# Trainium2: three transposes of a mixer step moved from TensorE to DMAs, and a log-sigmoid's sum taken inside the scan

**Profile.** How to read it: one execution, slowest core, us unless ns; L and a number is a source line. 1 busy time by engine, 2 the same in 40 slices (tenths; PEclk the granted TensorE clock), 3 DMA queues, 4 the chain that set the end, 5 groups by cost and what they waited for, 6 DMA issues and landing times.

```text
span 2665.9 us, 50651 instructions; the slowest of 8 cores (2657.8 to 2665.9 us)
## 1 busy us (share of the span) xinstructions
PE 2371.7 (89%) x14231; PEld 1174.0 (44%) x14486; DVE 1897.8 (71%) x3864; ACT 1514.2 (57%) x3257; POOL 1125.8 (42%) x1542
## 2 busy tenths in 40 slices
PE   1677878999999999999999995699999999999997
PEld 1233344445454545444554543344444444444443
DVE  3556755777777777777777775587787878788785
ACT  1535635666666666666666664364554646455562
POOL 2111114444444434443444433245555555555554
PEclk9788999999999999999999997799999999999999
DMA  9878311432431111110000007232111110201101
GB/s 172 145 130 148 87 48 48 76 57 58 76 63 49 34 40 49 49 41 17 33 33 33 20 30 215 76 100 80 44 55 65 45 64 32 80 30 67 48 32 48
DMA packets 75537, 174.37 MB, mean 65 GB/s; under 512 B 7465, under 2 KB 44841, under 8 KB 74578
## 3 DMA queue, kind: packets, MB, share of 16 engines
q1 hardware_dynamic: 48274, 128.10, 14.5%
q0 software_dynamic: 26992, 43.03, 11.7%
HBM read 180.03 MB, written 51.40 MB: 87 GB/s over the span
## 4 chain that ended last, share of the span: by engine, by line
PE 59%; DVE 15%; issue 9%; ACT 8%; DMA 5%; POOL 2%; DVEq 1%; ACTq 0%; another core or an unknown queue 0%; SPq 0%; POOLq 0%
PE bank L996 20%; PE bank L802 15%; PE bank L1008 11%; ACT P L1029 2%; DVE mrow L1558 2%; DVE bank L1553 2%; DMA w_ga<-w_ada 2%; ACT sq L1029 2%; DVE ya L1634 2%; ACT L1029 2%; PE bank L743 1%; DVE stats L1416 1%; PE bank L905 1%; PE bank L823 1%; DMA s_rows<-rowb 1%
## 5 line engine op out<-in xcount | busy, mean ns | idle before, releaser
L996 PE MATMUL bank<-h2T,w_up 128*128 128x512 bf16 x2759 | 609.9, 380 | 25.7 <-DVE acc L1750 16.0
L996 PEld LDWEIGHTS bank<-h2T,w_up 128*128 128x128 bf16 x2816 | 275.0, 98 | 358.7 <-issue 31.0
L1008 PE MATMUL bank<-w_down_sb,fbuf 128*128 128x512 bf16 x1376 | 305.0, 379 | 1.8
L1029 ACT ACTIVATE acc<-bank,cb,cw 128x512 f32<-128x512 f32 x352 | 272.1, 778 | 41.7 <-POOL fbuf L1967 40.7
L1827 POOL TENSOR_TENSOR rn<-mv,small 128x1 f32<-128x1 f32 x162 | 34.1, 210 | 609.6 <-DVE mv L1421 608.7
L1747 DVE SCALAR_TENSOR_TENSOR acc<-bank,cw,acc 128x511 f32<-128x511 f32 x352 | 261.4, 743 | 42.0 <-ACT acc L1029 33.3
L1750 DVE SCALAR_TENSOR_TENSOR acc<-bank,cw,acc 128x510 f32<-128x510 f32 x352 | 263.3, 748 | 37.7 <-DVE acc L1747 1.4
L1967 POOL TENSOR_TENSOR fbuf<-acc,acc 128x512 bf16<-128x512 f32 x176 | 223.9, 1272 | 29.5 <-ACT acc L1029 25.8
L1008 PEld LDWEIGHTS bank<-w_down_sb,fbuf 128*128 128x128 bf16 x1408 | 136.9, 98 | 161.5 <-issue 0.6
L1553 DVE COPY_PREDICATED bank<-cst,bank 128x256 f32<-128x256 int32 x264 | 110.9, 420 | 109.6 <-PE bank L905 109.4
L1029 ACT ACTIVATE halo<-bank 128x2 f32<-128x2 f32 x352 | 60.1, 171 | 219.6 <-PE bank L996 157.9
(11 more groups left out here) (251 smaller groups left out, 4788.5 us busy)
## 6 DMA issues: line engine op xcount, KB each, us to landing
xr<-x_main SPq DMA_DIRECT2D x33, 512.0 KB, 4.6
s_x<-xr SPq DMA_DIRECT2D x33, 512.0 KB, 3.5
xa<-s_x SPq DMA_DIRECT2D x33, 512.0 KB, 3.5
xb<-s_x SPq DMA_DIRECT2D x32, 512.0 KB, 3.4
out<-xb SPq DMA_DIRECT2D x32, 512.0 KB, 2.6
xr<-x_pre SPq DMA_DIRECT2D x31, 512.0 KB, 7.8
s_up<-w_up POOLq DMA_DIRECT2D x8, 1408.0 KB, 16.2
w_up<-s_up SPq DMA_DIRECT2D x11, 1024.0 KB, 9.4
```

The costliest lines, as they stand in the source:

```text
L996: m = te.matmul(bk[:, :], lhsT=w_up[c // 4][:, kc, (c % 4) * 128:(c % 4 + 1) * 128], rhs=h2T[:, kc, :], start=(kc == 0), stop=(kc == KC - 1))
L1008: m = te.matmul(bk[:, :], lhsT=fbuf[:, kk, s * 128:(s + 1) * 128], rhs=w_down[:, kk, half * 512:(half + 1) * 512], start=(kk == 0), stop=( ...
L1029: ac.activation(out=out, in_=in_, func=func, **kw).then_inc(s.sem, s.up(*event))
```

**Old kernel.**

- time, median of 3: 2666.35 us (2664.82 to 2668.27)
- profiled execution: its time, its span: 2667.69 us, 2665.9 us
- spans of the cores: 2657.8 to 2665.9 us
- busy: TensorE, VectorE, ScalarE, GpSimd: 2371.7 (89%), 1897.8 (71%), 1514.2 (57%), 1125.8 us (42%)
- chain that ended last: TensorE 59%, VectorE 15%, issue 9%, ScalarE 8%, DMA 5%, GpSimd 2%
- mean DMA rate: 65 GB/s; hardware queue 14.5% of 16 engines' span
- a load of one x tile, 512 KB: 4.6 us from issue to landing (median)

**Task.**

```python
def layer(x, c):                                   # D = 1024
    shift1, scale1, gate1, shift2, scale2, gate2 = split(silu(c) @ w_ada + b_ada)
    h = layer_norm(x) * (1 + scale1) + shift1
    qa, ka, va, ra, lra, qb, kb, vb, gates = split(h @ w_in)
    log_a = log_sigmoid(lra @ gla_w_lr + gla_b_lr) / 16
    # linear attention, 4 heads of 128 (keys) and 256 (values):
    #   S_t = diag(exp(log_a_t)) S_{t-1} + k_t^T v_t ;  o_t = q_t S_t   (in chunks)
    y_a = rms_norm(gla_chunked(qa, ka, va, log_a)) * silu(ra)
    # sliding attention: window 128, 16 query heads of 64, 2 key heads, sinks, partial rotary
    y_b = swa_with_sinks(partial_rope(qb), partial_rope(kb), vb, sinks)
    g_a, g_b = split(gates)
    y = sigmoid(g_a) * y_a + sigmoid(g_b) * y_b
    x = layer_norm(alpha * x + gate1 * (y @ w_o)) * ln1_g + ln1_b
    h2 = layer_norm(x) * (1 + scale2) + shift2
    u = conv_b + causal_conv3(h2 @ w_up, conv_w)   # 1024 -> 2 x 2816
    f = gelu(u_gate) * u_val
    return layer_norm(alpha * x + gate2 * (f @ w_down)) * ln2_g + ln2_b
```

**Modification.** In the mixers the transposes of qtm, of xn (from the second tile on) and of qm and km are issued as transposing DMAs on the SyncE queue, from SBUF to SBUF; TensorE's units and ScalarE's copies of them are gone. Normed x now lands untransformed in hT, and ScalarE and VectorE apply scale1 and shift1 there, in place, four 128 x 128 blocks each as before. qm and km lie in one tile, so that one DMA turns both, and queries and keys change places in kqT.

In the state pass log_sigmoid(z) = min(z, 0) - ln(1 + exp(-|z|)). Before, VectorE formed the difference in one instruction, and the scan summed it. Now ScalarE writes relu(-z) beside |z|, and the scan adds relu(-z) and the logarithm as its two data operands; the sign is turned in the factors behind it. The bank with z is now released by ScalarE's Relu. The rows come 2, 3, 3, 3, 1 behind the first five groups (before: 4, 4, 3, 1 behind four), VectorE's statistics of the third and fourth tile of the next group stand earlier in its list, and sh1row lies in another place.

```diff
-ROWS = {0: (0, 1, 2, 3), 1: (4, 5, 6, 7), 2: (8, 9, 10), 3: (11,)}
+ROWS = {0: (0, 1), 1: (2, 3, 4), 2: (5, 6, 7), 3: (8, 9, 10), 4: (11,)}
...
-DVE_PRE = [("ln0", "b", 0), ("ln", "n", 0), ("ln", "n", 1), ("z", "g", 0), ("z", "g", 1), ("w", "g", 0), ("G", "b", 0), ("z", "g", 2), ("G", "b", 1), ("w", "g", 1),
-           ("ln", "n", 2), ("G", "b", 2), ("z", "g", 3), ("G", "b", 3), ("w", "g", 2), ("ln", "n", 3), ("G", "b", 4), ("w", "g", 3), ("G", "b", 5),
+DVE_PRE = [("ln0", "b", 0), ("ln", "n", 0), ("ln", "n", 1), ("z", "g", 0), ("z", "g", 1), ("w", "g", 0), ("G", "b", 0), ("ln", "n", 2), ("z", "g", 2), ("G", "b", 1), ("w", "g", 1),
+           ("G", "b", 2), ("z", "g", 3), ("G", "b", 3), ("ln", "n", 3), ("w", "g", 2), ("G", "b", 4), ("w", "g", 3), ("G", "b", 5),
...
-PE_STEP = [("kqT", "t", 0), ("lra", "s", 0), ("sc", "t", 0), ("wo", "w", 0), ("kv", "s", 0), ("A", "t", 0), ("wo", "w", 1), ("U", "t", 0), ("sc", "t", 1),
+PE_STEP = [("lra", "s", 0), ("sc", "t", 0), ("wo", "w", 0), ("kv", "s", 0), ("A", "t", 0), ("wo", "w", 1), ("U", "t", 0), ("sc", "t", 1),
...
-           ("ga", "s", 0), ("ga", "s", 1), ("xT", "n", 0), ("gb", "s", 0), ("y", "t", 0), ("gb", "s", 1)]
...
+           ("ga", "s", 0), ("ga", "s", 1), ("gb", "s", 0), ("y", "t", 0), ("gb", "s", 1)]
...
-ACT_STEP = [("kqT", "t", 0), ("lra", "s", 0), ("sc", "t", 0), ("kv", "s", 0), ("v", "s", 0), ("sc", "t", 1), ("z", "s", 0), ("v", "s", 1), ("ln1", "w", 0),
+           ("ga", "s", 0), ("ga", "s", 1), ("gb", "s", 0), ("y", "t", 0), ("gb", "s", 1)]
+ACT_STEP = [("lra", "s", 0), ("sc", "t", 0), ("kv", "s", 0), ("v", "s", 0), ("sc", "t", 1), ("z", "s", 0), ("v", "s", 1), ("ln1", "w", 0),
...
-        qm = r2.put("qm", [128, 512], BF16)
-        km = r2.put("km", [128, 512], BF16)
+        qk = r2.put("qk", [128, 2, 512], BF16)
+        qm, km = qk[:, 0, :], qk[:, 1, :]
...
+        rz = [r0.put("rz%d" % i, [128, 512]) for i in range(2)]
...
-            for s in range(2, NSUB):
+            def turn_q(s):
+
+                sy.wait_ge(g_qtm.sem, g_qtm.of(s))
+                sy.wait_ge(a_qtm.sem, a_qtm.of(s, 1))
+                if s:
+                    sy.wait_ge(p_mix.sem, p_mix.of("sc", s - 1, 3))
+                sy.dma_start_transpose(out=qT[:, :, :], in_=qtm[:, :, :].rearrange("p a d -> p (a d)")).then_inc(d_qT.sem, d_qT.landed(s))
+
+            def turn_x(n):
+
+                sy.wait_ge(a_xn.sem, a_xn.of(n))
+                if n >= 2:
+                    sy.wait_ge(p_mix.sem, p_mix.of("gb", n - 2, 1))
+                else:
+                    sy.wait_ge(p_pre.sem, p_pre.of("G", NG - 1, 7))
+                sy.dma_start_transpose(out=hTs[n % 2][:, :, :], in_=xn[:, :]).then_inc(d_xT.sem, d_xT.landed(n))
+
+            def turn_qk(t):
+
+                sy.wait_ge(v_km.sem, v_km.of(t))
+                if t:
+                    sy.wait_ge(p_mix.sem, p_mix.of("o", t - 1, 1))
+                sy.dma_start_transpose(out=kqT[:, :, :], in_=qk[:, :, :].rearrange("p a b -> p (a b)")).then_inc(d_kq.sem, d_kq.landed(t))
+
+            for s in range(NSUB):
                 if s == LAST:
                     sy.wait_ge(d_cast_up.sem, d_cast_up.of(7))
                     load_up(0, 3)
-                store_x1(s - 2)
-                if s + 2 < NSUB:
+                if s >= 2:
+                    store_x1(s - 2)
+                turn_q(s)
+                if s + 1 < NSUB:
+                    turn_x(s + 1)
+                turn_qk(s)
+                if s >= 2 and s + 2 < NSUB:
...
-                bk = take("a", ("pz", g, h), v_ls, g, h)
+                bk = take("a", ("pz", g, h), a_z, g, h, "relu")
...
-            def kqT_(t, a):
-                bkb = take(6, ("kqT", t), a_kqT, t)[:, :].bitcast(BF16)
-                te.wait_ge(v_km.sem, v_km.of(t))
-                for i in range(8):
-                    src = (km if i < 4 else qm)[:, (i % 4) * 128:(i % 4 + 1) * 128]
-                    m = te.transpose(bkb[:, i * 128:(i + 1) * 128], src, ident_bf[:, :])
-                done(m, p_mix, "kqT", t)
-
             def A_(t, a):
                 bk = take(7, ("A", t), v_AT, t)
-                te.wait_ge(a_kqT.sem, a_kqT.of(t))
+                te.wait_ge(d_kq.sem, d_kq.of(t))
                 for h in range(4):
-                    m = te.matmul(bk[:, h * 128:(h + 1) * 128], lhsT=kqT[:, h, :], rhs=kqT[:, 4 + h, :], start=True, stop=True)
+                    m = te.matmul(bk[:, h * 128:(h + 1) * 128], lhsT=kqT[:, 4 + h, :], rhs=kqT[:, h, :], start=True, stop=True)
                 done(m, p_mix, "A", t)
...
-                    te.wait_ge(a_qT.sem, a_qT.of(t))
+                    te.wait_ge(d_qT.sem, d_qT.of(t))
...
-                if s >= 0:
-                    bkb = take(6, ("qT", s), a_qT, s)[:, :].bitcast(BF16)
-                    te.wait_ge(g_qtm.sem, g_qtm.of(s))
-                    te.wait_ge(a_qtm.sem, a_qtm.of(s, 1))
-                    for c in range(8):
-                        m = te.transpose(bkb[:, c * 128:(c + 1) * 128], qtm[:, 2 * c:2 * c + 2, :].rearrange("p a d -> p (a d)"), ident_bf[:, :])
-                    done(m, p_mix, "qT", s)
...
+                act(rz[h % 2][:, 0:W], bk[:, 0:W], AF.Relu, a_z, g, h, "relu", scale=-1.0)
...
-                act(pL[h][:, 0:W], pL[h][:, 0:W], AF.Exp, a_w, g, h, scale=-1.0 / 16.0, bias=totb[:, h:h + 1])
+                act(pL[h][:, 0:W], pL[h][:, 0:W], AF.Exp, a_w, g, h, scale=1.0 / 16.0, bias=totb[:, h:h + 1])
...
+                if n > 1:
+                    after(d_xT, n - 1)
+                elif n:
+                    after(p_mix, "xT", 0, 1)
...
             def xT(n, a):
+                if n:
+
+                    after(d_xT, n)
+                    for kc in range(4):
+                        act(hTs[n % 2][:, kc, :], hTs[n % 2][:, kc, :], AF.Identity, a_hT, *((n,) if kc == 3 else (n, kc)),
+                            scale=modcol[:, 1, kc:kc + 1], bias=modcol[:, 0, kc:kc + 1])
+                    return
...
-            def kqT_(t, a):
-                bkb = full(p_mix, ("kqT", t), "kqT", t)[:, :].bitcast(BF16).rearrange("p (i t) -> p i t", i=8)
-                if t:
-                    after(p_mix, "o", t - 1, 1)
-                act(kqT[:, :, :], bkb, AF.Copy, a_kqT, t)
...
-                if s >= 0:
-                    bkb = full(p_mix, ("qT", s), "qT", s)[:, :].bitcast(BF16).rearrange("p (c t) -> p c t", c=8)
-                    if s:
-                        after(p_mix, "sc", s - 1, 3)
-                    act(qT[:, :, :], bkb, AF.Copy, a_qT, s)
...
-                t = pt_[h % 2]
                 after(a_z, g, h, "ln")
-                bk = banks[bank_of[("pz", g, h)]]
-                done(ve.scalar_tensor_tensor(out=t[:, 0:W], in0=bk[:, 0:W], scalar=0.0, in1=t[:, 0:W], op0=ALU.min, op1=ALU.subtract), v_ls, g, h)
-                after(v_ls, g, h)
-                done(ve.tensor_tensor_scan(out=pL[h][:, 0:W], data0=one_col.to_broadcast([128, W]), data1=t[:, 0:W], initial=0.0,
-                                           op0=ALU.mult, op1=ALU.add), v_scan, g, h)
+
+                done(ve.tensor_tensor_scan(out=pL[h][:, 0:W], data0=rz[h % 2][:, 0:W], data1=pt_[h % 2][:, 0:W], initial=0.0,
+                                           op0=ALU.add, op1=ALU.add), v_scan, g, h)
                 after(v_scan, g, h)
                 if g:
                     after(a_w, g - 1, h)
-                done(ve.tensor_scalar(out=totb[:, h:h + 1], in0=pL[h][:, W - 1:W], scalar1=1.0 / 16.0, scalar2=None, op0=ALU.mult), v_tot, g, h)
+                done(ve.tensor_scalar(out=totb[:, h:h + 1], in0=pL[h][:, W - 1:W], scalar1=-1.0 / 16.0, scalar2=None, op0=ALU.mult), v_tot, g, h)
...
 
             def xT(n, a):
+                if n:
+
+                    after(d_xT, n)
+                    for kc in range(4, KC):
+                        done(ve.tensor_scalar(out=hTs[n % 2][:, kc, :], in0=hTs[n % 2][:, kc, :], scalar1=modcol[:, 1, kc:kc + 1],
+                                              scalar2=modcol[:, 0, kc:kc + 1], op0=ALU.mult, op1=ALU.add), v_hT, *((n,) if kc == KC - 1 else (n, kc)))
+                    return
...
```

More of the change, by code:

```diff
@@ L160 @@
 LAST, PREV = NSUB - 1, NSUB - 2
-PE_TURN = [("kqT", LAST, 0), ("sc", LAST, 0), ("wo", PREV, 0), ("A", LAST, 0), ("wo", PREV, 1), ("sc", LAST, 1), ("fxT", -1, 0), ("sc", LAST, 2), ("o", LAST, 0), ("fhalo", 0, 0),
+PE_TURN = [("sc", LAST, 0), ("wo", PREV, 0), ("A", LAST, 0), ("wo", PREV, 1), ("sc", LAST, 1), ("fxT", -1, 0), ("sc", LAST, 2), ("o", LAST, 0), ("fhalo", 0, 0),
            ("fxT", 0, 0), ("pt", LAST, 0), ("fhalo", 0, 1), ("sc", LAST, 3), ("fxT", 0, 1), ("pv", LAST, 0), ("fxT", 0, 2), ("fhalo", 0, 2), ("pt", LAST, 1),
            ("fxT", 0, 3), ("pv", LAST, 1), ("fup", 0, 0), ("fup", 0, 1), ("y", LAST, 0), ("fup", 0, 2), ("wo", LAST, 0), ("wo", LAST, 1), ("fup", 0, 3), ("fup", 0, 4)]
-ACT_TURN = [("kqT", LAST, 0), ("sc", LAST, 0), ("fln", -1, 0), ("sc", LAST, 1), ("ln1", PREV, 0), ("fln", 0, 0), ("sc", LAST, 2), ("fxT", -1, 0), ("o", LAST, 0),
```

(29 more changed lines are left out.)

**Predicted.** TensorE was taken to set the pace in the 33 mixer steps, busy 897.7 of 940 us. Taking 36 us (mixers) and 12 us (state pass) from 2666 gave 2618 us, range 2588 to 2662.

**Effect.** The kernel now needs 0.97% less time.

The changed kernel takes 2641 us (executions of 2639.6 to 2642.5) against 2667: ratio 0.9903, 95% interval 0.9884 to 0.9923, so 26 us less (21 to 31). All figures are of executions in which no die was held at a lower TensorE clock, as some of either kernel were. The profiled execution took 2642.47 us, its slowest core (6) 2640.9 us, the others 2624.3 to 2635.3.

The account below looks back on a forecast made before the run.

Parts of the forecast that it names:

- 36 us from the mixers: 33 mixer steps: 43 us of transposes taken off TensorE, less some given back as longer softmax waits, leaves 36 us.
- 12 from the state pass: State pass: less VectorE work, earlier bank release and shorter row stalls, counted together as 12 us.
- Eight transposes hold TensorE for 0.44 us: Mixer steps: 24 transposes leave TensorE, 3 x 0.44 = 1.3 us off a 37.56 us step, 43 us over 33.
- I keep 36 us: Mixers: of the 43 us, 36 remain after longer waits on ScalarE's and VectorE's softmax results.
- longer waits on softmax results: Mixers: TensorE has less to fill these waits with, so some of the 43 us comes back; 36 us kept.
- The DMAs must land in time: Mixers: a 256 KB transpose no slower per byte than a 512 KB load, 4.6 us, is hidden.
- normed x is ready 5 us ahead of its first user: Mixer step: normed x ready before 942.55 us, first user starts at 947.62; queries and keys have longer.
- The fear that all three take 8 us each: Mixers, one queue: third transpose some 3 us late per step, 99 us against 48 saved, near 2717; slower overall 0.17.
- 14.4 us of VectorE's work: State pass: VectorE loses 14.4 us of min-and-subtract; ScalarE pays about as much as VectorE saves.
- a bank released earlier: State pass: ScalarE's new Relu releases the bank two ScalarE passes and one VectorE pass earlier; TensorE waited 22.7 us.
- shorter stalls of the rows: State pass: fewer rows at the end of the first two groups shorten stalls; no size of its own within 12 us.

Follow-up runs that it names:

- scan part alone: Kernel before plus log-sigmoid's parts added in the scan, bank released by ScalarE's Relu, VectorE's new order; rows and mixers as before: ratio 0.9903 (0.9873 to 0.9933).

**Why the prediction held in its number and was wrong in its account.**

It forecast 2618 us, 2588 to 2662, as 36 us from the mixers and 12 from the state pass; 2641 was measured. The direction and the range held. The account did not, and that the number came so near is luck: **the whole gain is the state pass's. It ends 36.1 us earlier (the mixers begin at 328.2 us instead of 364.3, mean of the cores), and the mixers, from which three quarters were forecast, give 7 us back.** With the mixers' part alone the kernel took 1.0015 times as long as before (0.9996 to 1.0035).

1. *Eight transposes hold TensorE for 0.44 us, three sets per step, 43 us in 33 steps.* The size was right: TensorE has that work no more. The step that failed is the next one, "I keep 36 us". It subtracted 7 us for longer waits on softmax results as a guess and never asked what the removed units stood in front of. The waits on softmax results hardly grew; another one did, that of the transposes of y for the sum of the two branches. TensorE's waits for that sum on core 6, 1000 to 1480 us (us, times, longest), before and then after:

```profile
PE bank L947 <- POOL ybf L1929: 0.3, 1, 0.3
```

```profile
PE bank L964 <- POOL ybf L1946: 13.7, 13, 1.4
```

In the same stretch its waits for softmax results (P and PTp) were 14.2 us before and 15.3 after. Two of the three sets of transposes, those of the sliding queries and of x, lay between the second half of the sliding attention's output and the transposes of y. In that time VectorE scales the output (3.3 us) and GpSimd adds the branches. Before, in core 0, that sum and its reader:

```profile
942.41 2.35 POOL L1929 TENSOR_TENSOR ybf<-ya,tb 128x1024 bf16<-128x1024 f32 x1 [5.83 <-DVE tb L1671]
```

```profile
944.91 0.61 PE L947 MATMUL bank<-ident_bf,ybf 128*128 128x128 bf16 x8
```

The sum ended at 944.76 and TensorE came to it at 944.91: the chain was hidden with 0.15 us to spare, and in this step no wait showed. The changed kernel, core 6, VectorE's last part of the chain and GpSimd's:

```profile
1334.17 1.23 DVE L1688 SCALAR_TENSOR_TENSOR tb<-SB,tb 128x1024 f32<-128x1024 bf16 x1
```

```profile
1335.61 2.45 POOL L1946 TENSOR_TENSOR ybf<-ya,tb 128x1024 bf16<-128x1024 f32 x1 [6.38 <-PE bank L834]
```

It ends at 1338.06. TensorE, with 2 x 0.44 us less to do, is there at 1337.19 (its last matmuls of gb start at 1335.30 and last 1.89) and waits until 1338.20, 1.01 us. The chain itself is about as long as it was, 6.2 us before and 6.3 after from the last matmul of that output to the end of the sum; TensorE's work beside it fell from 6.3 to 5.4 us. Only the third set, that of the linear queries and keys, which stood behind y, shortened the step: 37.56 to 37.12 us in the steps read (37.21 in the median of steps 9 to 32 of all cores). With the transposes of y put behind the second half of gb, nothing else changed but their bank, the step fell to 36.10 us and the kernel to 0.9750 of the time before (0.9713 to 0.9788). That step is 1.46 us shorter than before, so the 1.3 us per step that were priced could be had, and the wait for that sum was what ate them.

2. *The DMAs must land in time; normed x is ready 5 us ahead of its first user.* True from step 9 on: transposes of x and of the linear queries and keys land in 3.3 and 3.1 us (median over all steps), and TensorE never waits for normed x. The fear that all three take 8 us each did not come; those of x alone took some 9 to 10.5 us in the median, by core, between 390 and 620 us. It failed in the first step, which was not looked at. There the transposes stand on SyncE's queue behind eight loads of w_o (the output projection's weights) that wait for GpSimd; xn was ready at 359.9 us and its DMA issued at 380.1, TensorE stood 20.1 us (core 6), and the step took 58.3 instead of 44.9 us (mean of the cores). With these three DMAs issued after the fourth load the step took 38.4 us, of which some 4 us came back in the next seven steps, and the kernel 0.9844 of the time before (0.9777 to 0.9911), 16 us less than the changed kernel.

3. *The state pass gains 12 us: 14.4 us of VectorE's work, a bank released earlier, shorter stalls of the rows.* All three were named and the sum was a third of what came. For the rows alone no number was given, though they are worth more than the whole sum: VectorE waited 33 to 36 us for row buffers to be stored and loaded again, five times, and everything behind them in its order with it. With the rows alone moved, these waits were 1.2 us, the mixers began 21.5 us earlier and the kernel took 20 us less (12 to 28); a row's store then landed in 1.2 us instead of 5.7, in a window where the DMA engines were busy a third of the time instead of all of it, because the next four loads of weights (1 MB each) went out behind the rows' first stores and no longer ahead of them. The scan part alone, with the row stalls left in place, took 26 us less (18 to 34) and began the mixers 19.4 us earlier. TensorE's 22.7 us of waits for the bank were gone in it, which is near that number; how much is the bank and how much VectorE's lighter work and new order was not tried apart. Together they brought the begin of the mixers forward by 36.1 us, 5 less than their sum.

So the forecast came within 1% of the time because two errors in opposite directions met: 24 us too little for the state pass and 43 too much for the mixers (36 forecast, 7 lost). In the mean of the cores the kernel gained 30.8 us; the slowest core gained less: its steps 3 to 5 took 42.3, 41.1 and 40.2 us (core 3: 40.7, 37.0 and 37.3). TensorE waited 4.4 us for normed x there, on core 3 not at all, and 2.8 us for ScalarE's copy of yT, which stands behind ScalarE's scale of that x. Between 400 and 620 us the core's transposes of x took 10.5 us in the median to land (core 3: 9.2).

What stays open: the 4.4 us behind the mixers that the scan part alone gained, and 2.1 in the changed kernel, were not traced to a cause, and neither were the slow transposes of x in the early steps.

**What to carry to other kernels.**

Before work is taken off the engine that sets the pace, ask of each unit what runs beside it: a unit that covers another engine's chain is worth its time only down to the end of that chain, and a chain that ends 0.15 us before its reader shows no wait in the profile before. When work moves to an in-order DMA queue, read that queue's order in the first step as well as in the steady one, since set-up loads that wait for another engine hold everything behind them. A store and reload of 2 KB that an engine waits for costs what the other transfers make of it, so it belongs where the DMA engines are idle, ahead of the next large loads and not behind them.

**What the runs showed of the hardware.**

In place in SBUF, VectorE's scale and shift of hT is a little faster than it was out of PSUM, but some of them take seven times as long. Durations in ns (min/median/max), before and then after:

```profile
L1537 DVE TENSOR_SCALAR hT<-bank,modcol x132: 331/334/345, 365.1 to 1583.3; 128x128 bf16<-128x128 bf16 x132
```

```profile
L1547 DVE TENSOR_SCALAR hT<-hT,modcol x128: 302/310/2352, 386.9 to 1561.9; 128x128 bf16<-128x128 bf16 x128
```

A set of four starts at 1335.31 and takes 3.01 us; GpSimd's sum of the branches runs from 1335.61 to 1338.06, and the set ends at 1338.32. Of the 128, the 34 that touch no GpSimd instruction took 0.31 us in the mean. The Trainium skill, "SBUF — State Buffer", section "Who interferes with whom", says that VectorE in a two-port mode contends with GpSimd: "Whoever issues first gets the shared pair for the whole instruction; the other **fully blocks** (not throttle)." The trace agrees, with 2.35 us as the longest of them beside a sum of 2.45 us; that these instructions run in such a mode is not shown by it. The wait of the scale costs nothing here, since hT is first read at 1340.46. The sum itself took 2.44 to 2.45 us with a whole set beside it and 2.34 to 2.35 us where no such set overlapped it (core 6), so some 0.1 us of TensorE's wait of 1.01 us may be due to it.

A transposing DMA of 128 x 1024 bf16 elements, SBUF to SBUF, landed in 3.1 to 3.3 us (median), about as fast as the plain loads of twice the bytes (3.8 us). Those of the sliding queries took 6.0 us. Between 400 and 620 us on the slowest core, those of x took 10.5 us in the median and 13.0 at most; what they met there was not tried.
